# Decoder step on eight cores: transposes of normed rows issued as DMA transfers from SyncE, gates of group 1 and last final norms placed elsewhere in the order

### Which function is being tuned?

```python
def _layer(h, ln_mix, w_in, lb, hg_norm, sinks, w_out, ln_mlp, w_up, w_down, S0, ck=None, cv=None):
    xn = _rmsnorm(h, ln_mix)
    zq, zf, zi, zg, sq, sk, sv = _split(xn @ w_in)
    o_hg, S_new = _hgrn2(zq, zf, zi, zg, lb, hg_norm, S0)      # linear attention, 4 heads of 128
    ...                                                        # o_swa: sliding window of 128 with a sink
    h = h + jnp.concatenate([o_hg, o_swa], axis=-1) @ w_out
    u = _rmsnorm(h, ln_mlp) @ w_up
    h = h + jnp.square(jax.nn.relu(u)) @ w_down
    return h, S_new, k_buf, v_buf
# prompt: (8, 4096, 1024), one sequence a core; sample: (128, 8, 1024); D_FF = 4096
y_prompt = _rmsnorm(hp, ln_final)
y_sample = _rmsnorm(hs, ln_final)
```

### Which lines change?

Three things change. From group 2 on for `n1T`, and from group 1 on for `n2T`, a prompt tile is turned by one transposing DMA transfer on SyncE's queue, from `xnb` straight to `xnT` or `hnT`; groups 0 (both steps), 1 (`n1T`) and 8 stay on TensorE. That is 24 and 28 tiles, 52 of 66. The eight gate steps of group 1 move from the end of the part before period 0 (places 73 to 79 there) to places 0.2 to 9 of period 0, and the attention of group 1 starts at place 10.5 with a pitch of 17.8, instead of 8.0 and 18.5. In the last two groups (7 and 8) `fina` and `finb` come one dense step sooner. The consumers wait on the transfers' semaphores.

```diff
@@ -152,7 +152,8 @@
             out += [f for n, f in due if n == 0 and f[0] == "finb"]
             due = [(n, f) for n, f in due if n > 0]
         if s[0] == "dn" and s[2] == 1 and s[3] == 1:
-            due += [(1, ("fina", s[1], s[4])), (2, ("finb", s[1], s[4]))]
+            late = 0 if s[1] >= NG - 1 else 1
+            due += [(late, ("fina", s[1], s[4])), (late + 1, ("finb", s[1], s[4]))]
     out += [f for _, f in sorted(due, key=lambda d: d[0])]
     return out
 
@@ -191,7 +192,6 @@
         other += tile_steps(LINEAR, 0, j, 29.0 + 9.0 * j)
         other += tile_steps(SOFTMAX, 0, j, 24.4 + 10.2 * j, 0.92)
         other += tile_steps(CLOSING, 0, j, 24.5 + 9.5 * j)
-    other += spread(gate_steps(1), 73.0, 79.0)
     order += merge(dense, other)
     for g in range(NG):
         other = []
@@ -207,7 +207,9 @@
                 other.append((("xr", g + 1, j), 2.0))
         if g + 2 < NG:
             p = inproj_steps(g + 2)
-            other += attention_steps(g + 1, 3.0 if g else 8.0, 19.5 if g else 18.5)
+            if g == 0:
+                other += spread(gate_steps(1), 0.2, 9.0)
+            other += attention_steps(g + 1, 3.0 if g else 10.5, 19.5 if g else 17.8)
             other += timed(p["f"], 66.0, 71.0) + timed(p["q"] + p["gg"], 73.0, 86.0)
             other += timed(p["sq"] + p["k"] + p["vs"] + p["v"], 88.0, 108.0)
             other += spread(gate_steps(g + 2), 88.0, 108.0)
@@ -444,6 +446,10 @@
     def om_of(g, j):
         return omT[0] if g == SMP else omT[j % 2]
 
+    def by_dma(s):
+
+        return (2 if s[0] == "n1T" else 1) <= s[1] < SMP
+
 
     def pb(i, n=512):
         return nc.alloc_psum_tensor("pb%d" % i, [128, n], F32)[:]
@@ -456,7 +462,7 @@
     shorts = []
     for s in order:
         k, r = s[0], s[1:]
-        if k in ("n1T", "n2T", "sct"):
+        if k == "sct" or (k in ("n1T", "n2T") and not by_dma(s)):
             shorts.append(s)
         elif k == "h1":
             shorts += [("A",) + r, ("T",) + r]
@@ -502,6 +508,7 @@
     lnmix_in, lnmlp_in, gfin_in = sig("lnmix_in"), sig("lnmlp_in"), sig("gfin_in")
     small_in, spf_ok = sig("small_in"), sig("spf_ok")
     x_in = [sig("x_in%d" % i) for i in range(9)]
+    n1_turned, n2_turned = [sig("n1_turned%d" % i) for i in range(G)], [sig("n2_turned%d" % i) for i in range(G)]
     y_out = [sig("y_out%d" % i) for i in range(9)]
     w_in = [sig("w_in%d" % i) for i in range(6)]
     c_in = [[sig("c_in%d_%d" % (i, p)) for p in range(2)] for i in range(8)]
@@ -511,6 +518,14 @@
     ss_out = [sig("ss_out%d" % i) for i in range(NS0)]
     kv_out, kvc_out, sp_out = sig("kv_out"), sig("kvc_out"), sig("sp_out")
     outputs = y_out + ss_out + [kv_out, kvc_out, sp_out]
+
+    def turned(s):
+
+        return (n1_turned if s[0] == "n1T" else n2_turned)[s[2]](s) if by_dma(s) else dve_short(s)
+
+    def turned_from(s):
+
+        return turned(s) if by_dma(s) else pe_short(s)
 
     def dense_evicted(s):
         return act_dense(s) if s[0] in ACT_EVICTS else dve_dense(s)
@@ -608,7 +623,7 @@
             ins.then_inc(*pe_dense.tick(s))
 
         def by_token(s, j, W, cols):
-            e.wait_ge(*dve_short(("n1T", s[1], j)))
+            e.wait_ge(*turned(("n1T", s[1], j)))
             bk = take_dense(s)
             src = xnT(s[1])
             for k in range(8):
@@ -619,7 +634,9 @@
         for s in order:
             k, g = s[0], s[1]
             B, TB = buf(g), width(g)
-            if k in ("n1T", "n2T"):
+            if k in ("n1T", "n2T") and by_dma(s):
+                pass
+            elif k in ("n1T", "n2T"):
                 nk = (k[:2], g, s[2])
                 bkb = take_short(s).bitcast(BF16)
                 e.wait_ge(*dve_normed(nk))
@@ -628,10 +645,12 @@
                     ins = tr(bkb[:, c * 128:(c + 1) * 128], xb[:, c * 128:(c + 1) * 128], ident)
                 ins.then_inc(*pe_short.tick(s))
             elif k in ("f", "q", "gg", "sq"):
-                e.wait_ge(*dve_short(("n1T", g, tiles_of(g) - 1)))
+                for j in range(tiles_of(g)):
+                    e.wait_ge(*turned(("n1T", g, j)))
                 by_feature(s, xnT(g), s[2])
             elif k == "k":
-                e.wait_ge(*dve_short(("n1T", g, tiles_of(g) - 1)))
+                for j in range(tiles_of(g)):
+                    e.wait_ge(*turned(("n1T", g, j)))
                 bk = take_dense(s)
                 W = weights(s, ZK)
                 src = xnT(g)
@@ -749,7 +768,8 @@
                     ins = mm(bk, lhsT=om[:, c, :], rhs=W[:, c, :], start=c == 0, stop=c == 7)
                 ins.then_inc(*pe_dense.tick(s))
             elif k == "up":
-                e.wait_ge(*dve_short(("n2T", g, tiles_of(g) - 1)))
+                for j in range(tiles_of(g)):
+                    e.wait_ge(*turned(("n2T", g, j)))
                 by_feature(s, hT(g), s[2] % 4)
             elif k == "dn":
                 half, nh, j = s[2], s[3], s[4]
@@ -1026,7 +1046,7 @@
             e.wait_ge(*rs_ok(s))
             if i >= NXB:
                 p = xnbs[i - NXB]
-                e.wait_ge(*pe_short((p[0] + "T",) + p[1:]))
+                e.wait_ge(*turned_from((p[0] + "T",) + p[1:]))
             stt(out=xnb[i % NXB], in0=xs, scalar=stat[npos[s] % NST][2][:, 0:1], in1=lnmix, op0=ALU.mult,
                 op1=ALU.mult).then_inc(*dve_normed.tick(s))
 
@@ -1075,23 +1095,17 @@
                 e.wait_ge(*dve_dense(("out", g, s[2], 1)))
                 if i >= NXB:
                     p = xnbs[i - NXB]
-                    e.wait_ge(*pe_short((p[0] + "T",) + p[1:]))
+                    e.wait_ge(*turned_from((p[0] + "T",) + p[1:]))
                 tt(out=xnb[i % NXB], in0=xres[xslot(g, s[2])], in1=lnmlp, op=ALU.mult).then_inc(*dve_normed.tick(s))
             elif k in ("n1T", "n2T"):
                 j = s[2]
-                e.wait_ge(*pe_short(s))
-                if k == "n1T":
-                    dst = xnT(g)
-                    if g > 1:
-                        e.wait_ge(*pe_dense(inproj_last[g - 1]))
-                else:
-                    dst = hT(g)
-                    if g == 1:
-                        e.wait_ge(*pe_dense(inproj_last[1]))
-                    elif 2 <= g < SMP:
-                        e.wait_ge(*pe_dense(("up", g - 2, 31)))
-                v.tensor_copy(out=dst[:, 0:8, j * 128:(j + 1) * 128],
-                              in_=sbank(s).bitcast(BF16).rearrange("p (a b) -> p a b", a=8)).then_inc(*dve_short.tick(s))
+                if not by_dma(s):
+                    e.wait_ge(*pe_short(s))
+                    if s == ("n1T", SMP, 0):
+                        e.wait_ge(*pe_dense(inproj_last[NG - 1]))
+                    dst = xnT(g) if k == "n1T" else hT(g)
+                    v.tensor_copy(out=dst[:, 0:8, j * 128:(j + 1) * 128],
+                                  in_=sbank(s).bitcast(BF16).rearrange("p (a b) -> p a b", a=8)).then_inc(*dve_short.tick(s))
                 if k == "n2T":
                     c = 8 if g == SMP else xslot(g, j)
                     e.wait_ge(*ssq2_ok(("n2", g, j)))
@@ -1467,6 +1481,20 @@
             n = 2048 if cid == ZK else 4096
             dma(out=wbf_d[cid][:, 0:n], in_=wring[sl][:, 0:n]).then_inc(*w_out[sl].tick(u, 16))
 
+        def turn(s):
+
+            k, g, j = s
+            nk = (k[:2], g, j)
+            if k == "n1T":
+                dst = xnT(g)
+                e.wait_ge(*pe_dense(inproj_last[g - 1]))
+            else:
+                dst = hT(g)
+                e.wait_ge(*pe_dense(inproj_last[1] if g == 1 else ("up", g - 2, 31)))
+            e.wait_ge(*dve_normed(nk))
+            nc.sync.dma_start_transpose(out=dst[:, 0:8, j * 128:(j + 1) * 128],
+                                        in_=xnb[xpos[nk] % NXB]).then_inc(*(n1_turned if k == "n1T" else n2_turned)[j].tick(s, 16))
+
         for j in range(G):
             stage_x(0, j)
         dma(out=lnmix, in_=lnmix_d).then_inc(*lnmix_in.tick("in", 16))
@@ -1489,6 +1517,8 @@
                 dma(out=gfin, in_=gfin_d).then_inc(*gfin_in.tick("in", 16))
                 for j in range(G):
                     stage_x(2, j)
+            elif k in ("n1T", "n2T") and by_dma(s):
+                turn(s)
             elif k == "xs":
                 stage_x(g, s[2])
             elif k == "xr":
```

### What does the profiler show before the change?

The page is one execution under the profiler, slowest core; times in us unless marked ns, Lnnn a source line. Parts: engine busy times, 40 slices in busy tenths (PEclk is TensorE's granted clock), DMA queues, the critical chain, the costliest instruction groups (busy, mean ns, idle before and its releaser), DMA issues.

```text
span 1658.8 us, 28684 instructions; the slowest of 8 cores (1645.6 to 1658.8 us)
## 1 busy us (share of the span) xinstructions
PE 1530.5 (92%) x9301; PEld 759.4 (46%) x9301; DVE 869.5 (52%) x1894; ACT 682.6 (41%) x1251; POOL 154.2 (9%) x200
## 2 busy tenths in 40 slices
PE   5788799998999989999999989999999999888998
PEld 2344344444444444444444444444444454444553
DVE  2655666255743666336752676336752566465223
ACT  3566524444253533445253532444343542513131
POOL 3012111101100000000000010000000012141000
PEclk9799899999999999999999999999999999999999
DMA  9936866789667742437344653437234662985321
GB/s 205 256 98 144 230 126 174 166 208 264 187 179 189 269 158 110 165 140 267 126 145 141 237 208 133 152 148 271 102 118 149 220 205 74 307 242 197 128 102 64
DMA packets 73455, 290.61 MB, mean 175 GB/s; under 512 B 10944, under 2 KB 28352, under 8 KB 50496
## 3 DMA queue, kind: packets, MB, share of 16 engines
q1 hardware_dynamic: 59872, 254.70, 44.4%
q0 software_dynamic: 13440, 34.08, 12.8%
HBM read 276.18 MB, written 48.63 MB: 196 GB/s over the span
## 4 chain that ended last, share of the span: by engine, by line
PE 80%; DVE 5%; issue 5%; ACT 5%; DMA 4%; DVEq 0%; ACTq 0%; POOL 0%; SPq 0%; POOLq 0%
PE pb L607 36%; PE pb L762 26%; PE pb L749 7%; PE pb L615 4%; DMA XR<-x 2%; PE pb L628 1%; ACT s_junk L831 1%; PE pb L661 1%; PE pb L669 1%; PE pb L639 1%; DMA wr<-wall 1%; ACT s_rl L980 1%; PE pb L692 1%; DMA wr<-wbf 0%; DMA sg<-st 0%
## 5 line engine op out<-in xcount | busy, mean ns | idle before, releaser
L607 PE MATMUL pb<-s_hnT,wr 128*128 128x512 bf16 x2176 | 511.2, 384 | 13.0 <-DVE s_hnT L1093 10.5
L762 PE MATMUL pb<-wr,aT 128*128 128x512 bf16 x2112 | 476.2, 380 | 0.7
L607 PEld LDWEIGHTS pb<-s_hnT,wr 128*128 128x128 bf16 x2176 | 206.1, 99 | 246.6 <-issue 29.6
L762 PEld LDWEIGHTS pb<-wr,aT 128*128 128x128 bf16 x2112 | 203.2, 98 | 237.8 <-issue 6.2
L980 ACT ACTIVATE s_rl<-pb 128x512 bf16<-128x512 f32 (+1 forms) x288 | 160.9, 561 | 339.5 <-PE pb L607 327.9
L1243 DVE TENSOR_TENSOR aT<-s_rl 128x512 bf16<-128x512 bf16 (+1 forms) x288 | 126.4, 442 | 269.2 <-ACT s_rl L980 268.3
L1252 DVE SCALAR_TENSOR_TENSOR XR<-pb,s_hrs,XR 128x512 f32<-128x512 f32 x132 | 99.0, 750 | 262.1 <-PE pb L762 262.1
L607 PE MATMUL pb<-xnT,wr 128*128 128x512 bf16 (+1 forms) x1024 | 219.8, 362 | 5.1 <-DMA wr<-wall 3.1
L607 PEld LDWEIGHTS pb<-xnT,wr 128*128 128x128 bf16 x1024 | 95.6, 98 | 112.9 <-issue 9.4
L831 ACT ACTIVATE s_junk<-XR 128x1024 bf16<-128x1024 f32 x99 | 104.4, 1054 | 59.3 <-DVE XR L1252 35.3
L1394 POOL TENSOR_TENSOR s_S_bf<-s_Sst,s_dec 128x512 bf16<-128x512 f32 x31 | 32.4, 1046 | 840.4 <-DVE s_Sst L1213 775.7
(11 more groups left out here) (191 smaller groups left out, 1530.7 us busy)
## 6 DMA issues: line engine op xcount, KB each, us to landing
wr<-wbf SPq DMA_DIRECT2D x155, 1024.0 KB, 6.3
XR<-x SPq DMA_DIRECT2D x64, 512.0 KB, 9.0
wr<-wall POOLq DMA_DIRECT2D x58, 512.0 KB, 11.0
wbf<-wr SPq DMA_DIRECT2D x21, 1024.0 KB, 12.1
y<-XR SPq DMA_DIRECT2D x32, 512.0 KB, 8.9
wr<-wbf SPq DMA_DIRECT2D x7, 512.0 KB, 7.0
sg<-st SPq DMA_DIRECT2D x9, 256.0 KB, 7.9
ss<-sg SPq DMA_DIRECT2D x9, 256.0 KB, 3.6
```

The costliest lines, as they stand in the source:

```text
L607: ins = mm(bk[:, 0:TB], lhsT=W[:, h, k, :], rhs=src[:, k, :], start=k == 0, stop=k == 7)
L762: ins = mm(bk, lhsT=aT(g)[:, fl, j * 128:(j + 1) * 128], rhs=W[:, f, :], start=fl == 0, stop=fl == 15)
```

### What were the times without the change?

| what | us |
|---|---|
| median of 3 runs | 1835.09 (1661.71 to 1899.74) |
| the profiled execution's own time | 1659.87 |
| its span, slowest core | 1658.8 |
| spans of the eight cores | 1645.6 to 1658.8 |
| PE busy | 1530.5 (92%) |
| DVE busy | 869.5 (52%) |
| ACT busy | 682.6 (41%) |
| chain that ended last: PE | 80% |
| chain that ended last: DMA | 4% |

### Did it help?

The edit saved 1.3% of the run time.

The changed kernel takes 1641.7 us (median of 4, 1639.95 to 1645.02). Its ratio to the kernel before is 0.9874, with a 95% interval of 0.9856 to 0.9891: 1.3% faster, where 2.2% was forecast. The profiled executions took 1659.87 us before and 1642.38 us after. (The median of all executions of the kernel before, 1749.76 us, contains some in a slower state of the chip; the ratio leaves them out.)

The account below looks back on a forecast made before the run. The prediction took TensorE to bound the kernel: 27 us from transposes, 9 from the gates less 1, and at most 1 from final norms, about 36 us, bring 1660 us to 1624 us (2.2% less), range 1600 to 1680.

Parts of the forecast that it names:

- TensorE bounds the kernel, and the transposes are on its path: In two periods of 172 us TensorE is busy 167.75 and 165.34 us; only work taken off it, or a closed gap, helps.
- The size of that term, 52 tiles for 27 us: Transposes leaving TensorE: 52 tiles at 0.45 to 0.69 us give 23 to 36 us, taken as 27.
- The gates, a gain of 8 us net: TensorE's 14.4 us gap after 157.4 us shrinks to some 5, gaining 9; period 0's fuller start takes 1 back.
- The transfers, cheap and their latency hidden: Each 256 KB transfer costs 1.6 us, 13 us a period; consumers come tens of us later, so latency is hidden.
- The way to the other side, a kernel of 1695 us for transfers of 10 us: Dearer transfers make weight loads about 28 us late in each of two or three early periods; slower by over 2%: 0.18.
- 36 us were forecast: Whole kernel: the sum of the gains from transposes, gates and earlier final norms (1 at most), about 36 us.

### Why was the prediction right about the transposes and wrong about the gates?

**Main cause.** The kernel became 1.3% faster (ratio 0.9874, interval 0.9856 to 0.9891) because TensorE, which bounds it, no longer turns 52 of 66 tiles. Period g is the stretch in which the MLP of group g runs. In periods 1 to 6, where the two kernels differ in the turning of 44 tiles alone, the median core went from 1134.8 to 1116.2 us, 18.6 us less or 0.42 us a tile; with the transfers as the only change it was 1116.3 us. The span of the slowest core fell by 17.5 us. With the gates' move as the only change the kernel took 1.0014 of the time before (0.9997 to 1.003), and from the last product's eviction to the last final norm it takes 0.3 us less.

**The gates' move is not without effect beside the transfers.** With the transfers as the only change the ratio was 0.9948 (0.991 to 0.9987), worse than with all three changes. The gap before period 0 and period 0 together took 201.0 us on the best core and 230.2 on the worst there, and 202.4 and 214.3 us with all three. So the moved gates bring nothing where no weight load is late, and 16 us on the worst core. With the transfers kept out of periods 0 and 1 they brought nothing that can be told: 0.9916 with the gates moved, and 0.991 and 0.994 (two executions) without. Why the transfers do less harm behind moved gates is open.

**TensorE bounds the kernel, and the transposes are on its path: right.** With the transfers as the only change periods 2 to 5 fell from 188.0 to 191.2 us each to 185.0 to 185.5 us, on every core.

**The size of that term, 52 tiles for 27 us: too high by 5 us.** The prediction took a value between 0.45 us (a tile in the chain of waits) and 0.69 us (its busy time by the page). The record of one product lasts 219 ns in the median, and eight of them pass in 0.45 us of the chain, so the records overlap, and a tile's busy time is more than what the next work waits for it. The chain's value was close: 52 x 0.42 is 22 us. (The shortest of the periods 2 to 5 give 0.38 us a tile, the median of their sum 0.47.)

**The gates, a gain of 8 us net: the step that failed.** The prediction read a gap of 14.4 us and took it for waiting that a later place would hide, with 5 us left and 1 given back. From the last `out` product's eviction to period 0 the time did shrink by 13.6 us, from 22.3 to 8.7 us, and period 0 took all of it back: with the gates' move alone the two together went from 207.6 to 209.3 us, a loss of 1.7 us where 8 were to be gained. Four heads of the gates are a chain of 17 us, in which ScalarE and VectorE wait for each other. ScalarE also evicts the MLP products, and in its queue the evictions stand behind gate steps: the fifth came 14.4 us after the first instead of 4.7. That is part of it at most. With the attention started later period 0 still took 192.5 us on cores without a late load, against 193.7; with the gates also spread over 1.7 times the stretch the fifth came after 10.4 us and period 0 took 193 to 195 us all the same. That the gates cost period 0 about the same in three arrangements is shown; why the time saved early is lost again in the attention of the period stays open.

**The transfers, cheap and their latency hidden: right in the steady periods, wrong in period 0.** A transfer of 256 KB lands in 6.3 us in the median, 3.0 at least and 24.9 at most on the slowest core, and TensorE waits for none of them. Their rate was estimated at 1.6 us of all DMA engines each. By the page, SyncE's DMA queue went from 44.4% of 1658.8 us to 52.3% of 1641.3 us, 122 us more or 2.3 us a transfer, for which there is room in periods with a DMA share of 0.5 to 0.8. What the prediction put at nothing is what they do to the transfers beside them when the DMA engines are full, as in period 0. In the changed kernel a cast load issued 3 us after a transposing transfer took 28.5 us to land, and the transfer itself 25.1; TensorE waited 9.9 us for such loads on core 4, where period 0 took 205.6 us and not the 193.7 of undisturbed cores. With the tiles of periods 0 and 1 turned on TensorE the same load took 14.0 us. The four cores without such a wait ended at 1627.1 to 1630.6 us, three with it at 1637.1 to 1640.2, and the slowest at 1641.3 us, as it lost some 10 us in later periods for another reason, which stays open. With the transfers as the only change it was worse, and the queue that issues them came into it: a transposing transfer holds SyncE's queue for 1.22 us at least, where a plain one takes 0.33, and one held it for 18.4 us, so that a weight store went out 29 us later than on the best core and the cast load behind it waited 23.5 us. That the transfers do it is shown from both sides: with those of periods 0 and 1 back on TensorE period 0 is even on all cores, at 199.2 to 200.6 us with the gates moved and at 183.9 to 185.8 without.

**What is missing, in sum.** 36 us were forecast and the slowest core's span fell by 17.5. As an estimate from the numbers above, the gates account for some 10 of the 18.5 us, the size of the transposes for 5, and the rest is late loads and other slowdowns of single cores, of which the slowest counts.

**The transfers of period 0 are worth more than their own time, too.** That was not foreseen. With the gates in their old place period 0 fell by 4.9 to 6.6 us on the best core for 8 tiles, 0.6 to 0.8 us each. Nor can TensorE then stand in front of a normed row that isn't ready, which cost one core 4.8 us in period 1 with the early tiles turned on TensorE. This fits the result that taking the early transfers away from the changed kernel made it slower (0.9916 with 0.9893 to 0.994, against 0.9874 with 0.9856 to 0.9891), late load or not; the intervals hardly part.

**The way to the other side, a kernel of 1695 us for transfers of 10 us: did not come,** as the transfers took a quarter of that. Its form, late weight loads in the early periods, was right, and it took part of the gain.

The Trainium skill, in the page "Advanced Engine Details and Errata", section "X-Bar Transpose (TRN2)", says that transposing DMAs are as fast as plain ones. This trace doesn't agree for transfers from SBUF to SBUF beside the other transfers of this kernel: 254.7 MB of the queue before took 736.5 us of all engines, 2.9 us per MB, and the 13.6 MB more took 122 us, 8.9 us per MB, three times as much. This figure includes what the transfers slowed the others by.

The Trainium skill, in "DMA: Bandwidth & Descriptors", section "Rules for kernel authors", advises to issue a DMA early and to wait on it late. The trace agrees for the consumers: with a landing of 6.3 us in the median and 25.1 at most in the whole kernel's eight traces, TensorE never waited on a transfer.

### What carries over to other kernels?

On a kernel that is bound by TensorE, transposes moved to the DMA engines pay about what a tile takes in the chain of waits (0.45 us there, 0.42 us measured), not its busy time of 0.69 us, as long as consumers come tens of us later. Look first at what moves on the DMA engines at the same time, and then at what stands behind the transfer in the issuing queue: where the engines are full, the load beside it can land twice as late (28.5 us for 14.0) and the queue can be held for many us (18.4 at most), and what comes late is the next weight, on some cores, of which the slowest counts. A gap in TensorE that is filled by a chain of two other engines need not be won by moving the chain: here a gap 13.6 us shorter made the two stretches together 1.7 us longer. First ask whether the queue that it goes to also evicts TensorE's products.

### What did the hardware show that was not expected?

- The issue of a transposing transfer on SyncE's queue took 1.22 us at least and 18.4 us at most (kernel with the transfers alone, core 3), against 0.33 us for a plain one when the queue is free.
- DMA engines that are busy all the time can move very little: with the transfers alone, core 3 moved 31 GB/s from 230 to 240 us at a DMA share of 1.44, and core 2 of the same execution 249 GB/s at 1.05. Both had four cast loads in flight then; core 3 had two transposing transfers besides.
- The same kernel on eight cores with the same work parts into cores with and without late loads: period 0 took 178.8 us on one and 208.0 us on another of one execution. The first difference between the two is one transposing transfer, issued at 193.9 and 197.0 us, which landed after 6.6 and 25.1 us. Which cores were hit differed from kernel to kernel.
